# Decoder layer on 8 cores: the order of the weight pieces behind the first FFN, and the piece at which the activations' slots begin

### What does this kernel compute?

```python
x = x + 0.5 * swiglu(rms_norm(x, ffn1_norm), ffn1_w_gate, ffn1_w_up, ffn1_w_down)
proj = rms_norm(x, mix_norm) @ w_in
c_q, c_kv, k_rope, q_d, k_d, v_d, g_a, g_b = split(proj)      # widths 384, 256, 32, 3*512, 3*512, 3*512, 1024, 1024
q  = rms_norm(c_q, q_norm) @ w_uq                             # latent attention, 8 heads
kv = rms_norm(c_kv, kv_norm) @ w_ukv
y_a = causal_attention(q, k_rope, kv) @ w_br_mla
y_b = dilated_mix(q_d, k_d, v_d, rel_bias) @ w_br_dil         # three groups, strides 1, 4, 16
x = x + (sigmoid(g_a + b_a) * y_a + sigmoid(g_b + b_b) * y_b) @ w_out
x = x + 0.5 * swiglu(rms_norm(x, ffn2_norm), ffn2_w_gate, ffn2_w_up, ffn2_w_down)
y = rms_norm(x, norm_final)                                   # x is 512 x 1024 f32, d_ff 2816
```

### Which lines change?

The list behind v1 becomes: v0, k2, v2 and k0 (16 pieces, all on the sequence's activations), then uq, own2 and the first eight gates pieces (19 direct pieces), then ukv. The banks, the waits and the places of the four transposes follow. `ACT_FROM`, the first piece that goes to the activations' slots, is now the last but one of those gates pieces (it was the eleventh of the late pieces), and its load waits for the last k0 piece. The hunks on ScalarE, VectorE and the first score's waits move the same drains and copies to the new places and are left out.

```diff
@@ -105,10 +105,7 @@
 OWN_PIECES = ("own1", "own2", "uq", "gates", "mla_out", "dil_out", "out", "up2", "up2_last", "down2")
 
 FIRST = ("latent", *["own1"] * 3, "latent", *["own1"] * 3, "rope", *["own1"] * 2)
-MIDDLE = ("v0", *["own2"] * 4, "v0", *["own2"] * 4, "v0", *["k2"] * 4, "v0", *["v2"] * 4)
-
-
-MIXED = ("k0", "gates", "gates") * PAIRS
+VALUES = ("v0", "k2", "k2") * 2 + ("v0", "v2", "v2") * 2 + ("k0",) * PAIRS
 
 
 LATE = ("gates",) * KM + ("mla_out",) * PAIRS
@@ -138,7 +135,7 @@
                 piece("ffn1_down", (last - first) * P, (KH * a + first) * P)
     wide = lambda name, count: (name, (name,) * count)
     for name, pieces in (("first", FIRST), wide("k1", 4), wide("v1", 4),
-                         ("middle", MIDDLE), wide("uq", KQ), ("mixed", MIXED), wide("ukv", 2), ("late", LATE),
+                         ("values", VALUES), wide("uq", KQ), wide("own2", KM), ("gates_a", ("gates",) * KM), wide("ukv", 2), ("late", LATE),
                          wide("dil_out", PAIRS), wide("out", KM), wide("up2", 2 * KM * 2), wide("up2_last", 2 * KM),
                          wide("down2", KF)):
         S[name] = len(WIDTH)
@@ -155,11 +152,11 @@
 SET_AT = dict(zip(SETS, (sum(list(SETS.values())[:n]) for n in range(len(SETS)))))
 SLOTS = sum(SETS.values())
 MLA_SLOTS, PASSING = 4, 7
-PASSING_FROM, ACT_FROM, W_FROM = S["first"] + RAW + 1, S["mixed"] + 24, S["late"] + RAW + 8
+PASSING_FROM, ACT_FROM, W_FROM = S["first"] + RAW + 1, S["ukv"] - 2, S["late"] + RAW + 8
 MLA_FROM, KEYS_FROM = W_FROM + 2 * SPLIT + 7, S["dil_out"] + RAW + 19
 LOGITS_FROM, BIAS_FROM = KEYS_FROM + SETS["raw_hid"] - MLA_SLOTS, KEYS_FROM + SETS["raw_hid"] - MLA_SLOTS + SETS["raw_logits"]
 LAST_PASSING = dict(zip(range(SET_AT["raw_hid"], SET_AT["raw_hid"] + PASSING),
-                        (S["ukv"] - 1,) * MLA_SLOTS + (S["mixed"],) + (S["uq"] - 5,) * 2))
+                        (S["ukv"] - 1,) * MLA_SLOTS + (S["values"] + 12,) + (S["values"] + 9,) * 2))
 
 DIRECT = {s for s, (name, _, _) in enumerate(SOURCE) if name in OWN_PIECES}
@@ -195,14 +192,13 @@
 _lay_out_slots()
 
 
-(Q_OWN1, Q_K1, Q_OWN2, Q_K2, Q_UQ), STAGES = range(5), 4
+(Q_OWN1, Q_K1, Q_K2, Q_UQ, Q_OWN2), STAGES = range(5), 4
 
 
 LATENT_AT, ROPE_AT = tuple(n for n, name in enumerate(FIRST) if name == "latent"), FIRST.index("rope")
-V0_AT = {n: i for i, n in enumerate(n for n, name in enumerate(MIDDLE) if name == "v0")}
-K0_AT = {n: i for i, n in enumerate(n for n, name in enumerate(MIXED) if name == "k0")}
-K0_BANK = MLA_K_BANK = (1, 0, 1, 0)
-MLA_V_BANK = (4, 5, 6, 3)
+V0_AT = {n: i for i, n in enumerate(n for n, name in enumerate(VALUES) if name == "v0")}
+K0_AT = {n: i for i, n in enumerate(n for n, name in enumerate(VALUES) if name == "k0")}
+K0_BANK, MLA_K_BANK, MLA_V_BANK = (7, 4, 5, 6), (4, 5, 6, 1), (4, 5, 0, 3)
 SCORE_BANKS = ((4, 5), (0, 1))
 GATE_BANK, MLA_OUT_BANK, DIL_BANKS, OUT_BANKS = (7, 2), 3, (2, 4), (0, 6)
 UP_BANKS = ((4, 5), (6, 7), (4, 5))
@@ -560,7 +556,7 @@
                     sp.wait_ge(piece_done, S["first"])
                 elif s == ACT_FROM:
 
-                    sp.wait_ge(piece_done, S["mixed"] + max(K0_AT) + 1)
+                    sp.wait_ge(piece_done, S["uq"])
                 elif s == W_FROM:
 
                     sp.wait_ge(piece_done, S["late"])
...
@@ -828,11 +822,12 @@
                 first, second = (bank[n] for n in SCORE_BANKS[u % 2])
                 if u == 0:
 
-                    pe.wait_ge(fold_taken, Q_UQ + 1)
+                    pe.wait_ge(fold_taken, Q_OWN2 + 1)
                     pe.wait_ge(key_copied, 1)
                     pe.wait_ge(mla_v_taken, 2)
                 if u == 1:
                     pe.wait_ge(mla_k_taken, PAIRS)
+                    pe.wait_ge(mla_v_taken, 3)
                 if u >= 2:
 
                     pe.wait_ge(logits_ready, u - 1)
@@ -972,8 +967,8 @@
 
             pe.wait_ge(cq_rooted, 1)
             pe.wait_ge(key_copied, 1)
-            for n, name in enumerate(MIDDLE):
-                s = S["middle"] + n
+            for n, name in enumerate(VALUES):
+                s = S["values"] + n
                 if name == "v0":
                     wait_piece(s)
                     for kk in range(2):
@@ -985,47 +980,43 @@
                             nc.tensor.matmul(bank[4 + b][:, :], act_hi[:, k, tokens], lo, start=False, stop=False)
                             last = nc.tensor.matmul(bank[4 + b][:, :], act_lo[:, k, tokens], hi, start=False, stop=k == KM - 1)
                     last.then_inc(piece_done, 1)
-                elif name == "own2":
-                    k = SOURCE[s][1]
-                    if k == 0:
+                elif name == "k2":
+                    if SOURCE[s][1] == 0:
 
                         pe.wait_ge(staged, Q_K1 + 1)
-                    own_pair(s, 0, own_act[:, k, :], k == 0, k == KM - 1)
-                elif name == "k2":
+                    phase_rows(s, bank[0][:, :], SOURCE[s][1])
+                elif name == "v2":
                     if SOURCE[s][1] == 0:
 
                         pe.wait_ge(v1_taken, 1)
                     phase_rows(s, bank[1][:, :], SOURCE[s][1])
                 else:
-                    phase_rows(s, bank[7][:, :], SOURCE[s][1])
-                if n == 5:
+                    if K0_AT[n]:
+
+                        pe.wait_ge(v0_taken, K0_AT[n])
+                    sequence_tile(s, bank[K0_BANK[K0_AT[n]]][:, 0:WINDOW], tokens=slice(0, WINDOW))
+                if n == 3:
 
                     pe.wait_ge(fold_taken, Q_K1 + 1)
                     pe.wait_ge(x_kept, 2)
                     turn_tiles(bank[3], x_own[:, :, :].rearrange("p k n -> p (k n)"), HALF).then_inc(x_turned, 1)
-                if n == 10:
+                if n == 6:
+                    turn_chunk(Q_K2)
+
+            pe.wait_ge(lq_ready, 1)
+            pe.wait_ge(v2_taken, 1)
+            for k in range(KQ):
+                own_pair(S["uq"] + k, 1, lq[:, k, :], k == 0, k == KQ - 1)
+            pe.wait_ge(staged, Q_K2 + 1)
+            for k in range(KM):
+                own_pair(S["own2"] + k, 0, own_act[:, k, :], k == 0, k == KM - 1)
+                if k == 3:
+                    turn_chunk(Q_UQ)
+            pe.wait_ge(k0_taken, 1)
+            for k in range(KM):
+                own_pair(S["gates_a"] + k, GATE_BANK[0], own_act[:, k, :], k == 0, k == KM - 1)
+                if k == 2:
                     turn_chunk(Q_OWN2)
-                if n == 15:
-                    turn_chunk(Q_K2)
-
-            pe.wait_ge(lq_ready, 1)
-            pe.wait_ge(staged, Q_OWN2 + 1)
-            for k in range(KQ):
-                own_pair(S["uq"] + k, 0, lq[:, k, :], k == 0, k == KQ - 1)
-            for n, name in enumerate(MIXED):
-                s = S["mixed"] + n
-                if name == "k0":
-
-                    pe.wait_ge(*((staged, Q_K2 + 1), (staged, Q_UQ + 1), (k0_taken, 1), (k0_taken, 2))[K0_AT[n]])
-                    sequence_tile(s, bank[K0_BANK[K0_AT[n]]][:, 0:WINDOW], tokens=slice(0, WINDOW))
-                else:
-                    k = SOURCE[s][1]
-                    if k == 0:
-
-                        pe.wait_ge(v2_taken, 1)
-                    own_pair(s, GATE_BANK[0], own_act[:, k, :], k == 0, k == KM - 1)
-                if n == 0:
-                    turn_chunk(Q_UQ)
 
             s = S["ukv"]
             wait_piece(s)
@@ -1033,7 +1024,7 @@
             for pair in range(PAIRS):
                 out = bank[MLA_K_BANK[pair]][:, :]
 
-                pe.wait_ge(*((k0_taken, 3), (k0_taken, 4), (mla_k_taken, 1), (mla_k_taken, 2))[pair])
+                pe.wait_ge(*((k0_taken, 2), (k0_taken, 3), (k0_taken, 4), (staged, Q_UQ + 1))[pair])
                 for k in range(KKV):
                     hi, lo = parts(s, k * WIDE + pair * P, P)
                     nc.tensor.matmul(out, hi, lat_hi[:, k, :], start=k == 0, stop=False)
...
...
...
```

More of the change, by code:

```diff
@@ L817, in turn_chunk @@
                     pe.wait_ge(fold_taken, q - 1)
-                if q == Q_K2:
+                if q == Q_UQ:
                     pe.wait_ge(x_rows_ready, 1)
-                if q == Q_UQ:
                     pe.wait_ge(q_rotated, 1)
@@ L1005, in _ @@
                     turn_tiles(bank[3], x_own[:, :, :].rearrange("p k n -> p (k n)"), HALF).then_inc(x_turned, 1)
-                if n == 10:
-                    turn_chunk(Q_OWN2)
-                if n == 15:
+                if n == 6:
                     turn_chunk(Q_K2)
             pe.wait_ge(lq_ready, 1)
-            pe.wait_ge(staged, Q_OWN2 + 1)
+            pe.wait_ge(v2_taken, 1)
             for k in range(KQ):
-                own_pair(S["uq"] + k, 0, lq[:, k, :], k == 0, k == KQ - 1)
-            for n, name in enumerate(MIXED):
-                s = S["mixed"] + n
-                if name == "k0":
-                    pe.wait_ge(*((staged, Q_K2 + 1), (staged, Q_UQ + 1), (k0_taken, 1), (k0_taken, 2))[K0_AT[n]])
```

(60 more changed lines are left out.)

### Where does the old version spend its time?

One profiled execution on the slowest core, in us unless ns is written; L12 is line 12 of the kernel. 1 busy time (PEld: TensorE's weight loads), 2 busy tenths in 40 slices (PEclk: granted clock), 3 DMA queues, 4 the chain that ended last, 5 costly groups with the idle time before them and its releaser, 6 DMA issues.

```text
span 622.9 us, 7036 instructions; the slowest of 8 cores (618.4 to 622.9 us)
## 1 busy us (share of the span) xinstructions
PE 604.0 (97%) x2885; PEld 443.9 (71%) x2885; DVE 261.0 (42%) x367; ACT 197.1 (32%) x295; POOL 23.0 (4%) x41
## 2 busy tenths in 40 slices
PE   7999999999999999999999999999999999999975
PEld 5787688887888888888878887775767746533432
DVE  3827754343333244544444453293654246110001
ACT  4723333332222233233324443173460135220200
POOL 0100102310000000000000001000000000000000
PEclk9999999999999999999999999999999999999998
DMA  7995295863444332222224444996957999999994
GB/s 208 299 340 167 68 70 143 115 108 134 137 135 136 101 94 67 73 67 53 71 90 121 126 136 143 327 290 239 281 182 249 286 343 338 317 342 324 323 341 169
DMA packets 36751, 117.56 MB, mean 189 GB/s; under 512 B 5064, under 2 KB 5320, under 8 KB 36720
## 3 DMA queue, kind: packets, MB, share of 16 engines
q1 hardware_dynamic: 34704, 113.28, 57.5%
q0 software_dynamic: 2016, 3.84, 5.6%
HBM read 115.86 MB, written 1.23 MB: 188 GB/s over the span
## 4 chain that ended last, share of the span: by engine, by line
PE 85%; DMA 8%; DVE 4%; ACT 2%; SPq 1%; issue 1%; DVEq 0%; ACTq 0%
PE bank L712 36%; PE bank L779 10%; PE bank L749 6%; PE bank L751 6%; PE bank L750 6%; DMA raw_ring<-in_down 3%; DMA raw_hid<-in_down 3%; PE bank L789 2%; DMA raw_ring<-in_ffn_up 2%; PE bank L761 2%; PE bank L876 2%; PE bank L763 1%; PE bank L762 1%; DVE w_lo L512 1%; PE bank L984 1%; ACT w_hi L501 1%
## 5 line engine op out<-in xcount | busy, mean ns | idle before, releaser
L512 DVE TENSOR_TENSOR w_lo<-raw_ring,w_hi 128x1024 fp32r<-128x1024 f32 (+1 forms) x94 | 104.3, 1117 | 169.2 <-ACT w_hi L501 168.9
L501 ACT ACTIVATE w_hi<-raw_ring 128x1024 fp32r<-128x1024 f32 (+2 forms) x95 | 90.7, 962 | 140.8 <-PE bank L751 63.1
L712 PE MATMUL bank<-act_hi,w_hi 128*128 128x512 f32 x352 | 109.9, 393 | 4.1 <-ACT w_hi L480 3.0
L712 PE MATMUL bank<-act_lo,w_hi 128*128 128x512 f32 x352 | 108.6, 390 | 0.0
L712 PE MATMUL bank<-act_hi,w_lo 128*128 128x512 f32 x352 | 108.5, 389 | 0.0
L712 PEld LDWEIGHTS bank<-act_hi,w_hi 128*128 128x128 f32 x352 | 65.1, 188 | 21.0 <-ACT w_hi L480 3.9
L712 PEld LDWEIGHTS bank<-act_lo,w_hi 128*128 128x128 f32 x352 | 66.0, 188 | 14.3 <-DVE act_lo L1365 0.4
L712 PEld LDWEIGHTS bank<-act_hi,w_lo 128*128 128x128 f32 x352 | 66.0, 188 | 14.0
L749 PE MATMUL bank<-hid_hi,w_hi 128*128 128x512 f32 x176 | 68.6, 390 | 1.0 <-DVE hid_lo L1425 1.0
L751 PE MATMUL bank<-hid_hi,w_lo 128*128 128x512 f32 x176 | 68.5, 389 | 0.0
L750 PE MATMUL bank<-hid_lo,w_hi 128*128 128x512 f32 x176 | 68.5, 389 | 0.0
(11 more groups left out here) (234 smaller groups left out, 635.2 us busy)
## 6 DMA issues: line engine op xcount, KB each, us to landing
raw_ring<-in_ffn_up SPq DMA_DIRECT2D x42, 512.0 KB, 3.7
raw_ring<-in_gates SPq DMA_DIRECT2D x16, 512.0 KB, 7.1
raw_ring<-in_ffn_down SPq DMA_DIRECT2D x16, 384.0 KB, 3.2
raw_ring<-in_k SPq DMA_DIRECT2D x12, 512.0 KB, 7.0
raw_ring<-in_ffn_down SPq DMA_DIRECT2D x16, 320.0 KB, 3.0
raw_ring<-in_up SPq DMA_DIRECT2D x10, 512.0 KB, 17.8
raw_ring<-in_down SPq DMA_DIRECT2D x10, 512.0 KB, 19.6
raw_hid<-in_up SPq DMA_DIRECT2D x9, 512.0 KB, 15.0
```

What stands on the lines that cost most here:

```text
L501: nc.scalar.activation(out, place, ACT.Copy).then_inc(hi_ready, 1)
L512: nc.vector.tensor_tensor(out, place, hi.bitcast(F32), ALU.subtract).then_inc(lo_ready, 1)
L712: last = nc.tensor.matmul(out, w[:, SPLITS[s] % SPLIT, tile * P:(tile + 1) * P], moving[:, k, :], start=k == 0 and w is w_hi and moving is ...
```

### How fast was the old version?

| | |
|---|---|
| timed runs, us | 641.94, 643.42, 625.09 (median 641.94) |
| profiled execution, its own time / its span, us | 624.7 / 622.9 |
| cores, us | 618.4 to 622.9 |
| busy: PE / weight load / DVE / ACT | 604.0 / 443.9 / 261.0 / 197.1 us |
| DMA | 117.56 MB, mean 189 GB/s over the span |
| granted TensorE clock | 0.996 to 1.000 on every core |

### What did the forecast say?

The prediction took the weight stream to bound the kernel: 2.6 MB behind, 1.5 MB regained, 1.1 MB left at 338 GB/s is 3.3 us, so 624.7 + 3.3 = 628.0 us, range 620 to 644 us.

### Faster or slower?

Slower: a run takes 1.0% more time than it did.

| | before | after |
|---|---|---|
| timed runs, us | 641.94, 643.42, 625.09, 624.28 | 631.22, 630.85, 648.95, 630.73 |
| profiled execution, its own time / its span, us | 624.7 / 622.9 | 631.2 / 629.4 |
| mean span of the eight cores, us | 620.8 | 627.1 |
| busy: PE / weight load / DVE / ACT, us | 604.0 / 443.9 / 261.0 / 197.1 | 604.8 / 444.4 / 261.3 / 197.5 |
| DMA | 117.56 MB, 189 GB/s | 117.56 MB, 187 GB/s |

The change makes the kernel slower by 1.0%: the ratio after to before is 1.010, with an interval of 1.0071 to 1.0129, about 6.3 us.

The account below looks back on a forecast made before the run.

Parts of the forecast that it names:

- What sets the end: Tail: the last 37 us of the chain of waits are in_down loads; DMA engines full from about 490 us.
- TensorE's own time: 420 to 486 us: TensorE busy without a gap, same matmuls in another order, so no time expected from it there.
- When the slots open: The activations' slots open when the last k0 tile ends: near 467 us instead of 483.8, 17 us earlier.
- What stands still until then: Load queue halts from near 450 us until 467, with 18 other slots in use: 5 pieces, 2.6 MB, behind.
- What is made up between 467 and 490 us: Weight stream at 338 GB/s against 271 before: gains 1.5 MB in 22.5 us, staying 1.1 MB behind.
- a stream below the full rate: 467 to 490 us: ring slots free too slowly, all 2.6 MB stay lost; 637.4 us; slower by over 2%: chance 0.07.

Follow-up runs that it names:

- run 299: Not a label: 299 is a rate in GB/s. The run meant is the changed kernel repeated unaltered: 633.05 and 633.29 us.

### Why was the prediction right in its mechanism and wrong in its size?

The main cause of the measured outcome: the end of this kernel is set by the stream of weights, which from 490 us on moves some 330 GB/s, and the new order lets 1.91 MB less through before that moment (15.17 instead of 17.08 MB between 420 and 490 us). That is 5.8 us; the kernel became 1.0% slower, 6.3 us.

- **What sets the end.** The prediction said that the loads of the down weights set it and that the same matmuls in another order bring TensorE nothing. The first held: with the last 38 pieces loaded only in part, the two kernels took 614.2 and 613.1 us, and the loss was gone. Over the 110 us from 490 to 600 the stream moved 326 to 332 GB/s, and the sums go by that. The Trainium skill, "HBM Reference", section "Specifications (TRN2)", gives about 358 GB/s as one core's share when both cores of a pair stream; in the traces here, with all eight cores streaming, it was those 326 to 332.
- **TensorE's own time.** The prediction gave it nothing; the traces show that the cores reach the ukv product at 482.6 us on average instead of 484.5, in part because direct pieces in a row took 0.88 us each (7 in 6.16 us) and 0.93 between k0 tiles. That bought nothing, as the stream was what TensorE then waited for: 6.0 us of waits for loads in the tail before, 11.6 after, as the mean of the cores.
- **When the slots open.** Foretold near 467 us, from 483.8; the load was issued at 465.0 us on the slowest core. Held.
- **What stands still until then.** Foretold: the free slots end at the third last of the first gates pieces, issued near 450 us, and the stream is 2.6 MB behind by 467. Issued by 451 us; 2.57 MB behind, as the mean of the cores. A little of that agreement is luck: the slots opened 2 us earlier than foretold, and in these 2 us 0.2 MB landed already. SyncE waited 14.0 us for the last product that reads the activations. When the slots were made to begin four pieces earlier in the stream and nothing else was changed, that wait was 24.1 us, 3.97 MB were missing at 490 us, and the cores at a granted clock of 0.985 or more took 12.0 us more than those of the kernel before. The page "DMA: Bandwidth & Descriptors" of the Trainium skill, section "Anatomy of one DMA — SWDGE (gpsimd) path", says that the DMA engines don't wait on semaphores and that every such wait happens on the issuing sequencer. The trace agrees: during SyncE's wait of 14.0 us nothing behind the held load was issued, and the stream fell to 0 to 1 GB/s between 455 and 464 us.
- **What is made up between 467 and 490 us: the step that failed.** The prediction had 338 GB/s against 271 and so 1.5 MB. Measured as the mean of the cores it was 300 against 272, 0.65 MB. In the first 2 us after the opening only 112 GB/s landed, in the next 13 us 278, and the full 330 came only then. The prediction took the best rate of a stretch well into the full flow (500 to 510 us) and applied it from the first microsecond. So 1.91 MB stayed behind instead of 1.1, and 3.3 us became 5.8. It had named a stream below the full rate as the way to a larger loss, for want of free slots; that reason was not the one, as the slowest core issued 12 loads between 465.0 and 472.2 us and its DMA engines had a busy share of 0.99 from 467 to 480. The Trainium skill, "DMA: Bandwidth & Descriptors", section "Anatomy of one DMA — SWDGE (gpsimd) path", puts about 2 us of fixed cost on one DMA, a figure for loads that GpSimd issues, and most of it on the confirmation behind the last byte. What the trace has, with loads that SyncE issues, is shorter: 13 GB/s in the first microsecond after the opening and 212 in the second. Why the 13 us behind it ran at 278 stays open: taking out GpSimd's load of a gain from that stretch changed the rate from 285 to 302 GB/s, the slowest core by 0.3 us and the mean core by 1.5, in one execution, which leaves room for a small share and not for the whole.
- **The predicted time.** 628.0 us for an execution like the profiled one; that one took 631.2 on the same measure, and the three counted executions 630.7 to 631.2. The loss was forecast at half its size. Of the two halves of the change, moving the gates pieces behind k0 alone cost 2.7 us (ratio 1.0043, 1.0028 to 1.0058); the move of the own2 pieces was not measured alone.

### What carries over to other kernels?

When a kernel's tail is bound by a stream of loads in a fixed order, judge a reordering by the bytes that are through when the full stretch begins, not by how early some buffers open: list which load waits for which use, and find the first one that is held. Work that frees its buffer when it is used, and quickly (here the direct pieces, 0.9 us for 512 KB), keeps such a queue moving when it stands among slow pieces; gathered behind them, it leaves the queue with nothing free. And a queue that had stood still was refilled at less than its best rate at first (286 GB/s over the first 25 us, against 330 behind them); price what it makes up by the rate of such a refill.

### What did the runs show of the hardware?

A queue of 512 KB loads that had stood still gave 112 GB/s in its first 2 us, 278 in the next 13 and 330 in the 10 after that. In the repeated run of the same kernel it was 74, 285 and 326, and the run with the slots begun four pieces earlier had 66, 302 and 313. The DMA engines were counted as busy all the time in the second stretch (share 0.97 to 1.02 on seven of the eight cores between 466 and 480 us, at 254 to 310 GB/s); a full share is not a full rate. Of two neighbouring cores (0 and 1, 2 and 3, and so on) the one whose first load was issued earlier moved more in the 13 us: in the repeated run 299 to 313 GB/s, the later one 254 to 277, in all four pairs. Why was not tested. Direct f32 pieces took 0.88 us when many stood in a row and 0.93 us when two at a time stood between other products.
